# Plain fp32 operands in the output projection of a one-core transformer layer

**Profiler page.** The page is one execution under the profiler, slowest core; times in us unless marked ns, Lnnn a source line. Parts: engine busy times, 40 slices in busy tenths (PEclk is TensorE's granted clock), DMA queues, the critical chain, the costliest instruction groups (busy, mean ns, idle before and its releaser), DMA issues.

```text
span 1594.2 us, 21762 instructions
## 1 busy us (share of the span) xinstructions
PE 1573.1 (99%) x7432; PEld 1310.2 (82%) x7432; DVE 1054.3 (66%) x1811; ACT 688.0 (43%) x1422; POOL 58.9 (4%) x52
## 2 busy tenths in 40 slices
PE   6999999999999999999999999999999999999998
PEld 5888888888888888888888888888888888888886
DVE  7965556565468755953678777766555555497666
ACT  7433333333244444633566655433333333344454
POOL 0000000000000000050222100000000000000000
PEclk9999999999999999999999999999999999999999
DMA  5343222222485333443222422332333332874343
GB/s 175 112 138 120 99 99 99 99 99 99 152 329 186 112 95 97 126 102 83 53 55 66 161 91 80 112 119 99 99 111 115 114 111 73 299 244 137 94 133 119
DMA packets 157735, 195.59 MB, mean 123 GB/s; under 512 B 43617, under 2 KB 96993, under 8 KB 157665
## 3 DMA queue, kind: packets, MB, share of 16 engines
q1 hardware_dynamic: 157520, 194.42, 37.8%
q10 hardware_dynamic: 144, 0.26, 0.0%
HBM read 145.89 MB, written 48.76 MB: 122 GB/s over the span
## 4 chain that ended last, share of the span: by engine, by line
PE 95%; DVE 2%; DMA 1%; ACT 1%; issue 1%; SPq 0%; DVEq 0%; ACTq 0%
PE bank L601 92%; PE bank L822 1%; PE bank L836 1%; DMA stage_u<-in_ffn_w_up 1%; PE bank L631 1%; PE bank L750 0%; DVE hn L1390 0%; DVE raw L1506 0%; DMA a_raw<-hidden_forms 0%; ACT forms L939 0%; DVE slot L1454 0%; DVE forms L1427 0%; ACT x_res L945 0%; ACT slot L966 0%; DVE w L1362 0%
## 5 line engine op out<-in xcount | busy, mean ns | idle before, releaser
L601 PE MATMUL bank<-forms,slot 128*128 128x512 f32 x3744 | 852.1, 389 | 0.7 <-DVE forms L1427 0.3
L601 PEld LDWEIGHTS bank<-forms,slot 128*128 128x128 f32 x3744 | 701.8, 188 | 147.4 <-issue 1.4
L601 PE MATMUL bank<-b_ring,a_ring 128*128 128x512 f32 x1848 | 420.6, 389 | 0.1
L601 PEld LDWEIGHTS bank<-b_ring,a_ring 128*128 128x128 f32 x1848 | 346.5, 188 | 72.3 <-DVE b_ring L1558 0.5
L1002 ACT ACTIVATE buf<-bank 128x512 f32<-128x512 f32 x120 | 71.5, 598 | 333.9 <-PE bank L601 332.7
L1523 DVE TENSOR_TENSOR buf<-buf,bank 128x512 f32<-128x512 f32 x120 | 82.1, 686 | 181.9 <-PE bank L601 94.3
L1020 ACT ACTIVATE a_ring<-a_raw 128x512 fp32r<-128x512 f32 x154 | 97.0, 630 | 211.0 <-DMA a_raw<-hidden_forms 211.0
L1555 DVE TENSOR_TENSOR a_ring<-a_raw,a_ring 128x512 fp32r<-128x512 f32 x154 | 106.2, 689 | 108.8 <-ACT a_ring L1020 108.7
L601 PE MATMUL bank<-w,hT 128*128 128x512 f32 (+1 forms) x576 | 116.9, 358 | 0.6 <-DVE w L1362 0.6
L601 PE MATMUL bank<-hT,w 128*128 128x512 f32 x480 | 114.3, 394 | 0.0
L601 PEld LDWEIGHTS bank<-w,hT 128*128 128x128 f32 x576 | 93.6, 189 | 15.8 <-DVE w L1362 0.8
(11 more groups left out here) (126 smaller groups left out, 1177.8 us busy)
## 6 DMA issues: line engine op xcount, KB each, us to landing
a_raw<-hidden_forms SPq DMA_DIRECT2D x154, 256.0 KB, 2.7
hidden_forms<-buf SPq DMA_DIRECT2D x148, 256.0 KB, 2.1
stage_g<-in_ffn_w_gate SPq DMA_DIRECT2D x22, 1024.0 KB, 5.5
stage_u<-in_ffn_w_up SPq DMA_DIRECT2D x22, 1024.0 KB, 7.9
down_w<-in_ffn_w_down SPq DMA_DIRECT2D x16, 1024.0 KB, 9.0
x_res<-in_x SPq DMA_DIRECT2D x16, 512.0 KB, 8.2
stage_qkv<-in_attn_w_qkv SPq DMA_DIRECT2D x32, 256.0 KB, 3.7
stage_o<-in_attn_w_o SPq DMA_DIRECT2D x64, 128.0 KB, 2.9
```

The costliest lines, as they stand in the source:

```text
L601: mm = pe.matmul(psum, lhs, rhs, start=(first and n == 0 and v == 0), stop=(last and n == len(parts) - 1 and v == 2), skip_group_check=True)
```

**Old kernel.**

- time, median of 2 runs: 1596.6 us (1596.28 to 1596.92)
- span of the profiled execution: 1594.2 us
- TensorE matmul busy: 1573.1 us (99%) x7432
- TensorE weight load busy: 1310.2 us (82%)
- VectorE busy: 1054.3 us (66%) x1811
- ScalarE busy: 688.0 us (43%) x1422
- GpSimd busy: 58.9 us (4%)
- chain that ended last: TensorE 95%, VectorE 2%, DMA 1%, ScalarE 1%, issue 1%

**Reference program.**

```python
x = x + 0.5 * swiglu(rmsnorm(x, ffn1_norm), ffn1_w_gate, ffn1_w_up, ffn1_w_down)
hm = rmsnorm(x, mix_norm)
qkv = hm @ w_qkv + b_qkv                      # 16 query heads, 4 key/value heads, 64 wide
# chunks of 64 tokens; each attends to itself and the chunk before it
scores = einsum('bcqkgd,bcskd->bckgqs', q, kb) / sqrt(64)
probs = softmax(concatenate([scores, sink]))[..., :-1]
o = einsum('bckgqs,bcskd->bcqkgd', probs, vb).reshape(1, 1024, 1024)
x = x + (o @ w_o + b_o)                       # the output projection
x = x + 0.5 * swiglu(rmsnorm(x, ffn2_norm), ffn2_w_gate, ffn2_w_up, ffn2_w_down)
out = rmsnorm(x, final_norm)
```

**Modification.** The attention output goes from PSUM to a plain fp32 tile in one ScalarE copy, and a weight block from the stage to a plain fp32 tile in one ScalarE copy. The VectorE subtractions for both are gone. A unit of the projection is four plain fp32 matmul calls instead of twelve fp32r ones. The two new tiles lie at the addresses of `hT` and `w`. The semaphore `wo_ready` counts the weight copies in place of `proj_ready`, and `o_ready` is now raised by ScalarE.

```diff
+    wo_at = at("wo_at", 96, [P, 6, 2, KD * P])
+    o_T = at("o_T", 32, [P, 2, 2, KD, HALF])
...
             def load_wo(m):
                 if m >= 2:
-                    sp.wait_ge(proj_ready, S_O + m - 1)
+                    sp.wait_ge(wo_ready, m - 1)
...
                 if j == 0:
-                    pe.wait_ge(proj_ready, S_O + 2 * group + 2)
+                    pe.wait_ge(wo_ready, 2 * group + 2)
                 pe.wait_ge(o_ready, 8 * half + 4 * heads + j + 1)
                 pe.wait_ge(ring_free, r + 1)
-                three_passes(banks[4 + r % RING][:, :],
-                             [((hT[:, half, 0, 4 * heads + f, rows], hT[:, half, 1, 4 * heads + f, rows]),
-                               (w[:, o_slots(group)[f // 2], 0, f % 2 * HALF:(f % 2 + 1) * HALF],
-                                w[:, o_slots(group)[f // 2], 1, f % 2 * HALF:(f % 2 + 1) * HALF]))
-                              for f in range(4)], True, True).then_inc(ring_full, 1)
+                for f in range(4):
+                    mm = pe.matmul(banks[4 + r % RING][:, :], o_T[:, half, 0, 4 * heads + f, rows],
+                                   wo_at[:, o_slots(group)[f // 2], 0, f % 2 * HALF:(f % 2 + 1) * HALF],
+                                   start=f == 0, stop=f == 3, skip_group_check=True)
+                mm.then_inc(ring_full, 1)
...
                 act.activation(
-                    hT[:, half, 0, 4 * i:4 * i + 4, j * P:(j + 1) * P].rearrange("p e (c q) -> p e c q", c=2),
-                    banks[2][:, :].rearrange("p (c e q) -> p e c q", c=2, e=4), ACT.Copy).then_inc(o_hi_done, 1)
+                    o_T[:, half, 0, 4 * i:4 * i + 4, j * P:(j + 1) * P].rearrange("p e (c q) -> p e c q", c=2),
+                    banks[2][:, :].rearrange("p (c e q) -> p e c q", c=2, e=4), ACT.Copy).then_inc(o_ready, 1)
...
-                hi_of(stage_o[:, m % 2, :], w[:, slot_, 0, :])
+                act.activation(wo_at[:, slot_, 0, :], stage_o[:, m % 2, :], ACT.Copy).then_inc(wo_ready, 1)
...
-            def take_output(u):
-                half, i, j = u // 8, u % 8 // 4, u % 4
-                dve.wait_ge(o_hi_done, u + 1)
-                def heads(v):
-                    return hT[:, half, v, 4 * i:4 * i + 4, j * P:(j + 1) * P].rearrange("p e (c q) -> p e c q", c=2)
-                dve.tensor_tensor(heads(1), banks[2][:, :].rearrange("p (c e q) -> p e c q", c=2, e=4),
-                                  heads(0).bitcast(F32), ALU.subtract).then_inc(o_ready, 1)
-            def lo_wo(m):
-                slot_ = o_slots(m // 2)[m % 2]
-                lo_of(S_O + m, stage_o[:, m % 2, :], w[:, slot_, 0, :], w[:, slot_, 1, :])
...
-            take_output(14)
...
-            lo_wo(10)
-            lo_wo(11)
```

More of the change, by code:

```diff
@@ L275, in trunk @@
         proj_ready = sem("proj_ready")
+        wo_ready = sem("wo_ready")
         ring_full = sem("ring_full")
@@ L315, in trunk @@
         pv_done = sem("pv_done")
-        o_hi_done = sem("o_hi_done")
         o_ready = sem("o_ready")
@@ L958, in plain_hi @@
                     elif q and b == 2:
-                        act.wait_ge(proj_ready, S_O + 16)
+                        act.wait_ge(wo_ready, 16)
                     elif b == 3:
@@ L1813, in maxima @@
                 for s in range(2):
-                    if u >= 2 and s == 0:
-                        take_output(u - 2)
                     b = 2 * u + s
@@ L1887, in _ @@
                 tile += 1
-                if u == 7:
-                    lo_wo(0)
-                    lo_wo(1)
             dve.wait_ge(b_o_added, TT)
@@ L1897, in _ @@
                 take_probs(u - 1)
-                lo_wo(u - 6)
                 add_o(0, 2 * (u - 8) + 1)
-            take_output(14)
             v_lo(15)
@@ L1910, in _ @@
             add_o(1, 3)
-            take_output(15)
             normed_form(1, 1)
             add_o(1, 4)
-            lo_wo(12)
-            lo_wo(13)
             add_o(1, 5)
@@ L1925, in _ @@
             add_o(1, 9)
-            lo_wo(14)
-            lo_wo(15)
             add_o(1, 10)
```

**Effect.** Run time went up by 1.4%.

| | before | after |
|---|---|---|
| time, median | 1596.6 us | 1618.3 us (1618.16 to 1618.38) |
| ratio | | 1.0137, 95% interval 1.0107 to 1.0166 |
| span of the profiled execution | 1594.2 us | 1616.2 us |
| TensorE matmul busy | 1573.1 us x7432 | 1595.2 us x7304 |
| VectorE busy | 1054.3 us x1811 | 1022.7 us x1779 |

The kernel became 21.7 us slower, by measurement beyond doubt and by less than 2%. Timed again, beside 13 runs of the kernel before, the ratio was 1.0135 (1.0118 to 1.0152), 1617.56 against 1596.06 us. VectorE has 31.6 us less work, TensorE is busy 22.1 us longer, and the span grew by 22.0 us.

A forecast was written before the change was run, and what follows sets the result against it. The prediction took TensorE to bound the kernel: 32 projection units at 0.57 us more each make 18 us, less 0.6 us of waits, giving 1615 us, range 1604 to 1626, with chance 0.82 for within 2%.

The forecast's parts named there:

- TensorE bounds the stage, VectorE's relief is worth 0.6 us: Output projection, first token half: waits hold only TensorE; of some 30 us taken from VectorE, only 0.6 us ends its waits.
- An fp32 product is two records of two cycles a column: Projection matmuls: a plain fp32 product of 512 columns is two records of 427 ns, a unit eight records, 3.4 us.
- 18 us less 0.6: Whole projection: 0.57 us more a unit times 32 units gives 18 us, less 0.6 us of TensorE waits removed.
- 0.57 us more than now: Each projection unit on TensorE: 3.4 us in plain fp32 against 2.85 us for twelve fp32r matmuls.
- the 2.85: Projection unit before the change: 2.95 us on the chain, put at 2.85 us without its last matmul's tail.
- The 3.4 us after: Projection unit after the change: eight fp32 records of 427 ns at two cycles a column.
- The way to a faster kernel, one cycle a column: Projection: serial score records, weight-load-bound transposes; unit 1.85 us, 32 us saved, 1565 us; chance 0.08 for over 2% faster.
- A lower clock under the fp32 products: Projection: a lower granted clock makes the kernel over 2% slower; chance 0.10 shared with longer records.
- Longer records: Projection: fp32 records over about 0.55 us make the kernel over 2% slower; chance 0.10 shared with a lower clock.
- threshold of about 0.55 us a record: Projection: fp32 record length above which the kernel would be slower by over 2%.

**Why the prediction was right.**

The main cause: TensorE is the only engine on the chain through the whole output projection, but for one wait of 0.6 us in the kernel before, and a product of 512 columns costs it 2 x 429 = 858 ns in plain fp32, against 3 x 228 = 683 ns as three fp32r matmuls. Four products a unit and 32 units make 32 x 4 x 0.175 = 22.4 us more, less one wait of 0.6 us: 21.8, where 21.7 us were measured (1596.6 to 1618.3 us).

- **TensorE bounds the stage, VectorE's relief is worth 0.6 us.** This held. With the subtractions left out and twelve fp32r matmuls kept a unit, the kernel took 1595.44 us, against 1596.06; with fp32 matmuls and the subtractions put back, 1618.18 us against 1617.56. Each way it is 0.6 us, no more than the spread of the single times, but the size of the one wait that the profile showed. The profiles confirm it: the wait is gone in the first of the two kernels and back in the second. 31.6 us less on VectorE bought nothing else.
- **An fp32 product is two records of two cycles a column.** This was taken from the fp32 transposes (109 ns for 128 columns) and the count of the records of the attention scores (240 for 120 products), and it held: 429 ns a record for 512 columns and, with the projection's products cut into narrower ones, 216 for 256 and 112 for 128, where two cycles a column would be 427, 213 and 107. The Trainium skill, "FP8 and Floating Point Precision", section "TensorE Precision Notes", gives four passes through the array for true fp32, high and low parts of both operands by each other. By that a product would take 4 x 512 / 2.4 = 853 ns, an estimate from the page; the trace agrees with 858 ns, in two records.
- **The sum came out at 18 us less 0.6, and 22 less 0.6 was true.** The mis-sized term was "0.57 us more than now" a unit. The prediction took the 2.95 us of a unit that follows the scores and subtracted 0.1 us as the tail of its last matmul. But such a unit has some 0.2 us in front of its matmuls; one that follows the transposes takes about 2.75 us, and the 2.85 is the mean of the two kinds. The 3.4 us after was bare, eight times two cycles a column, with nothing for that start. The trace after has 3.63 and 3.44 us, a mean of 3.535. The difference of like with like is 0.68 us, and 32 times that is 22 us. The forecast of 1615 us was about 3 us low by this term, and the range of 1604 to 1626 us held the result.
- **The way to a faster kernel, one cycle a column, was ruled out.** The prediction read 68 ns a record of 128 columns from the scores and allowed that they might not overlap. They do: the two records of a pair, on rows 0 to 63 and 64 to 127 of the array, start 7 ns apart. With all records of rows 0 to 63 ahead of those of rows 64 to 127, a block of sixteen took 1.64 us in place of 1.09, and the kernel 1627.3 us. The Trainium skill, "TensorEngine Tiling (Array Packing)", section "Overview", says that a contraction of 64 rows or less leaves room for more than one tile in the array at a time. The trace agrees: a pair on both halves comes every 112 ns, and so does a record that stands alone, a factor of 2 for these two tiles.
- **And it would not have been worth its sum.** The prediction priced that way, a unit of 1.85 us, at 32 us of TensorE time saved, all of it on the end. With two fp32r matmuls a product a unit has as little, 8 x 0.228 = 1.83 us of TensorE, and the kernel took 1585.1 us, 11 us under the kernel before. VectorE's weight splits, which plain fp32 does not need, held TensorE for 4.7 us there. But even with less work than that (two matmuls in the woven half, one behind it and no splits for the latter) the kernel took 1576.9 us, 19 us less and not 32. In the woven half the loop from the scores over the softmax to the value products takes 8.5 us at full clock, against 9.1 us of TensorE's period before. With one matmul a product everywhere, TensorE has 81 us less to do than in the changed kernel, and the kernel was 31 us faster, at 1586.6 us. A period grew to 9.8 us there: TensorE waited 2.7 us in each and then worked part of the time at the 1.2 GHz level, where the scores took 2.06 us and not 1.09. The rest of the loop, from the scores' end to the first value product, took 5.55 us with two matmuls and with one.
- **Neither way to a much slower kernel came.** A lower clock under the fp32 products: the mean granted clock of the changed kernel is 0.999. Longer records: they took 429 ns. The prediction's threshold of about 0.55 us a record was itself wrong: 2% is 32 us, 1 us a unit, and (2.85 + 1.0) / 8 gives 0.48 us. The measured record is under that too.

The price is independent of the surroundings: with only the 16 units behind the attention in fp32 the kernel took 1607.5 us, about in the middle, and the traces give 0.68 us a unit in both halves.

**What to carry to other kernels.**

Price plain fp32 on TensorE as it measured here, four cycles a column (858 ns for 512 columns), and three fp32r passes as three cycles a column and about 14 ns a matmul (683 ns). Splitting work on another engine counts only where the profile shows TensorE waiting for it. Read the rate of a form from records that cannot overlap, and compare units that have the same neighbours, or the difference picks up the neighbour's cost. When a stage is bound by one engine, look up how long the dependence loop beside it is before pricing a saving: here 9.1 us of TensorE hid a loop of 8.5, so one matmul a product less won 0.6 us a period, and the next one won nothing from the loop and lost more than that again (a period of 9.8 us), because TensorE ran part of each period at the lower clock. Before moving a load ahead of a store, look up who waits for the store: here the move cost 4 us.

**What the runs showed of the hardware.**

- The fixed part of a matmul is smaller in fp32 than in fp32r. An fp32r matmul takes 228 ns for 512 columns (the kernel before: 3744 of them in 852.1 us; 227 ns from start to start) and 120 ns for 256 (from start to start), 13 to 15 ns over one cycle a column. An fp32 record has 2 to 5 ns over two cycles a column. So the price of fp32 against three passes is 858 / 683 = 1.26, not 4/3. Why is open; the runs do not tell whether the weight load behind a faster matmul makes the 14 ns.
- The first unit behind the scores, whose matmuls use 64 rows each, takes some 0.2 us more on the chain than one behind the transposes, in fp32r (2.95 against 2.75 us) and in fp32 (3.63 against 3.44 us) alike, and also with 32 records a unit (3.77 against 3.57 us). In fp32, by the starts, the unit's first record comes 202 ns behind the last score, where score pairs are 112 ns apart, and its second 534 ns after the first, where the later ones are 429 ns apart. The scores pay as much where they begin, behind the value products. It is paid once per change, not per record. The Trainium skill, "TensorEngine Tiling (Array Packing)", section "Key Properties", says that a change of the tiling mode drains TensorE; the trace agrees, with these 0.2 us, though it shows only the gap and not what fills it.
- Fewer matmuls made a period longer: 9.1 us with three fp32r matmuls a product, 8.5 us with two (waits of 0.8 us in a period, granted clock 1.00), 9.8 us with one (waits of 2.7 us, granted clock 0.85 on the mean of a period). The kernel with full TensorE work in that half was 5.4 us faster than the one with a third of it.
- Score records of 128 columns on the two halves of the array's rows start 7 ns apart, and a pair takes the 112 ns of one record. In an order that kept one half to itself for ten of sixteen records, a block took 0.55 us longer.
